# A mixture-of-experts decoder layer: the down matrix loaded ahead of the next gate matrix

### What does this kernel compute?

```python
def expert_block(args):
    xb, e = args                      # 128 token rows, an expert
    a = xb @ w_gate[e]                # (128, 1024) @ (1024, 512)
    bb = xb @ w_up[e]                 # (128, 1024) @ (1024, 512)
    return (jax.nn.silu(a) * bb) @ w_down[e]   # (128, 512) @ (512, 1024)
...
y = zeros.at[buf_tok].add(y_rows * buf_w[:, None])
```

### What was edited?

SyncE's loop over the experts issues the two loads of down (i-1) first and then those of gate (i) and up (i). Before, those of down (i-1) stood between gate (i) and up (i). Each load keeps its wait for its own buffer; nothing on the other engines changes.

```diff
             def further(i):
-                x.load(sp, i, i, (0,))
                 x.load(sp, i - 1, i - 1, (2,))
-                x.load(sp, i, i, (1,))
+                x.load(sp, i, i, (0, 1))
 
             x.load(sp, 1, 1, (0, 1))
             with sp.Fori(2, E) as i:
                 further(i)
             x.load(sp, E - 1, E - 1, (2,))
```

### Where does the old version spend its time?

How to read it: one execution, slowest core, us unless ns; L and a number is a source line. 1 busy time by engine, 2 the same in 40 slices (tenths; PEclk the granted TensorE clock), 3 DMA queues, 4 the chain that set the end, 5 groups by cost and what they waited for, 6 DMA issues and landing times. The chain is left out here.

```text
span 1393.1 us, 18124 instructions
## 1 busy us (share of the span) xinstructions
PE 1319.0 (95%) x6426; PEld 1078.5 (77%) x6426; DVE 826.6 (59%) x1010; ACT 716.2 (51%) x805; POOL 343.8 (25%) x180
## 2 busy tenths in 40 slices
PE   8999999999998888999997999999999999999994
PEld 5778888888788885887886688887777777777783
DVE  4401111612156665454356688988888888889883
ACT  5412111122277663112435477777777777777772
POOL 0200000000055600000000433434455454445511
PEclk9999999999999999999998999999999999999997
DMA  5232111224141203346435699999999999999992
GB/s 228 84 106 69 45 59 46 83 90 142 46 124 32 53 26 113 105 124 205 145 136 193 239 356 371 364 371 367 361 360 365 367 365 377 366 354 361 358 326 58
DMA packets 96656, 290.46 MB, mean 208 GB/s; under 512 B 38880, under 2 KB 41440, under 8 KB 72032
## 3 DMA queue, kind: packets, MB, share of 16 engines
q1 hardware_dynamic: 81632, 262.54, 52.3%
q0 software_dynamic: 9216, 16.81, 4.8%
q10 hardware_dynamic: 5760, 10.49, 2.0%
HBM read 267.72 MB, written 38.83 MB: 220 GB/s over the span
## 5 line engine op out<-in xcount | busy, mean ns | idle before, releaser
L1692 DVE TENSOR_TENSOR moe_w_lo<-raw_early,moe_w_hi 128x2048 fp32r<-128x2048 f32 x128 | 292.6, 2295 | 54.0 <-ACT moe_w_hi L1688 53.9
L1688 ACT CAST moe_w_hi<-raw_early 128x2048 fp32r<-128x2048 f32 x128 | 243.5, 1908 | 62.8 <-DMA raw_early<-in_w_exp_gate_dram 42.2
L175 DVE TENSOR_TENSOR w_in_lo<-w_in_raw,w_in_hi 128x1024 f32 (+1 forms) x26 | 31.9, 1226 | 226.2 <-ACT w_in_hi L165 224.8
L1692 DVE TENSOR_TENSOR moe_w_lo<-raw_late,moe_w_hi 128x2048 fp32r<-128x2048 f32 x64 | 146.2, 2284 | 19.5 <-ACT moe_w_hi L1688 19.5
L114 PE MATMUL proj_acc_ps<-w_in_hi,h_hi 128*128 (+1 forms) x384 | 149.6, 390 | 0.0
L115 PE MATMUL proj_acc_ps<-w_in_hi,h_lo 128*128 (+1 forms) x384 | 149.4, 389 | 0.0
L116 PE MATMUL proj_acc_ps<-w_in_lo,h_hi 128*128 (+1 forms) x384 | 149.4, 389 | 0.0
L1688 ACT CAST moe_w_hi<-raw_late 128x2048 fp32r<-128x2048 f32 x64 | 122.2, 1910 | 0.0
L1662 POOL DMA_INDIRECT out_dram<-moe_y,moe_out_row_of x32 | 61.3, 1917 | 205.2 <-ACT moe_y L1759 205.2
L114 PE MATMUL moe_gate_ps<-moe_w_hi,moe_xt_hi 128*128 128x512 f32 x256 | 105.5, 412 | 3.9 <-DVE moe_gate_rows L1969 2.2
L114 PE MATMUL moe_y_ps<-moe_w_hi,moe_ht_hi 128*128 128x512 f32 x256 | 102.0, 398 | 2.1 <-DVE moe_ht_lo L1739 2.1
(11 more groups left out here) (290 smaller groups left out, 2756.9 us busy)
## 6 DMA issues: line engine op xcount, KB each, us to landing
raw_early<-in_w_exp_gate_dram SPq DMA_DIRECT2D x64, 1024.0 KB, 13.4
raw_early<-in_w_exp_up_dram SPq DMA_DIRECT2D x64, 1024.0 KB, 13.3
raw_late<-in_w_exp_down_dram SPq DMA_DIRECT2D x64, 1024.0 KB, 11.9
w_in_raw<-in_w_in_dram SPq DMA_DIRECT2D x30, 512.0 KB, 3.5
merge_gate<-gates_scratch SPq DMA_DIRECT2D x32, 256.0 KB, 3.2
gates_scratch<-pair_staged ACTq DMA_DIRECT2D x24, 256.0 KB, 2.1
norm_x<-in_x_dram SPq DMA_DIRECT2D x8, 512.0 KB, 10.4
out_x<-in_x_dram SPq DMA_DIRECT2D x8, 512.0 KB, 6.0
```

The source lines that it names most:

```text
L175: eng.tensor_tensor(self.lo[:, c % 2, q * self.SL:(q + 1) * self.SL, :], self.raw[:, q % 2] if raw is None else raw, self.hi[:, c % 2, q * ...
L1688: self.nc.scalar.copy(self.w_hi[:, h, :], self.raw[h]).then_inc(self.w_hi_done[h], 1)
L1692: eng.tensor_tensor(self.w_lo[:, h, :], self.raw[h], self.w_hi[:, h, :].bitcast(F32), ALU.subtract).then_inc(self.w_lo_done[h], 1)
```

### What were the times without the change?

| what | value |
|---|---|
| median of three runs | 1398.51 us |
| profiled execution, its time and its span | 1395.14 us, 1393.1 us |
| mean granted TensorE clock | 0.982 |
| TensorE / VectorE / ScalarE / GpSimd busy, share of the span | 95% / 59% / 51% / 25% |
| moved by DMA | 290.46 MB |
| cast of a half on ScalarE (L1688), mean | 1908 ns |
| subtraction for a half on VectorE (L1692), mean | 2295 ns |
| `silu` (L1713) of one expert, and of the next, starts at | 1000.51, 1019.74 us |

### Faster or slower?

The changed kernel took 1562.54 us, the median of four runs (1549.9 to 1567.9), beside 1399.33 us for the kernel before (1397.78 to 1407.78).

The account below looks back on a forecast made before the run. The prediction took the DMA engines and TensorE as both full; the change closes a loop of 21.1 to 22.4 us in place of 19.2, over 30 turns 57 to 96 us more: 1470 us, range 1432 to 1500.

Parts of the forecast that it names:

- What bounds the stage: Expert stage: DMA engines at 1.01 of their time and TensorE at 97.8 of 100 us are both full before the change.
- The idle time of the DMA engines: Expert stage after the change: the DMA engines idle 2 to 3 us in each turn of the loop.
- The direction: Whole kernel: slower by over 0.2%, chance 0.92; faster by over 0.2%, chance 0.03.
- The other outcome: DMA queue: so much outstanding that the engines never run dry and order is worth nothing; stays at 1398 us; within 0.2%, 0.05.
- The loop: Expert stage: down buffer free, four loads, second gate half's cast and subtraction, product, first down half's subtraction: 21.1 to 22.4 us.
- The base: Expert stage before the change: one expert takes 19.2 us, from 1000.51 to 1019.74.
- The clock: TensorE in the expert stage: waits for the gate matrix after the change; no size given for it.

### Why the prediction missed

**What was measured, and its cause.** The change made the kernel 163 us slower (1562.54 against 1399.33 us). The main cause: the change takes the head start from the load of the first gate half. The load is now issued only after the second half of the down matrix has been subtracted from, and behind that half's own reload. The next second down half in turn waits, through the program order of ScalarE, VectorE and TensorE, for the gate half. One turn of this loop sets the expert's time: 23.81 us in place of 18.60. Leaving gate as late but putting it ahead of the down reloads brought the kernel to 1433.97 us; releasing gate's first half from the second down half and its reload, to 1442.94 us; giving gate's first half its old place and holding back only the second, to 1424.96 us.

**The sum, split by runs.** Being held until both down buffers are free, with gate in the lead, costs 34 us (1433.97 against 1400.24). Standing behind the down reloads, at the full clock in both kernels, costs 89 us more (1523.41 with gate behind and 12 matmuls more per expert to keep TensorE busy, against 1433.97): about 2.8 us per expert (22.46 against 19.68 us), of which some 2.3 are a longer way from issue to cast (7.55 against 5.30 us in one turn of each) and 0.5 the issue of the down load ahead. Filling TensorE's gap gives back the last 39 us (1562.54 against 1523.41): some 31 of it (30 turns of 1.02 us, an estimate from the mean stretch from gate cast to the cast of the transposes, 10.68 against 9.66 us) is the fallen clock; the rest lies in a shorter way from issue to cast (7.56 in place of 7.99 us), whose cause stays open. The split holds for this order of removal; the parts need not add up in another.

**What bounds the stage: right.** Before the change the stage ran at a DMA share of 1.01 and TensorE at 97.8 of 100 us, with each load issued as its buffer came free. That nothing is gained by moving the down loads, and that the stage would leave both bounds, was forecast and came true: 0.78 and 82.4. The idle time of the DMA engines, forecast as 2 to 3 us a turn, is about 5 (22% of 23.8).

**The direction: right.** The other outcome, a queue so full that order is worth nothing, did not come. The DMA engines did run dry (share 0.78 in place of 1.01).

**The loop: wrong path.** The prediction started it at the first down half's free buffer, let four transfers pass (11.5 to 12.8 us) and closed it over the second gate half, the hidden product and the subtraction of the first down half: 21.1 to 22.4 us. But the first gate half waits in SyncE's order for the *second* down buffer, and it is this half that ScalarE waits for; the second gate half was cast without a wait in the turn read. Once the first gate half is there, the second one's cast and subtraction and the hidden product do follow, as in the prediction, but then the transposes of the hidden rows, their cast, and the cast and the subtraction of the second down half. At the full clock that path is the 22.6 us of one turn from gate cast to gate cast (1135.41 to 1158.00 with TensorE kept busy): 15.0 us on the engines and in the issue of the down load, 7.55 from the gate issue to the cast. The prediction had 7.6 us for engines and 13.5 to 14.8 for loads. That its 22.4 us lie so near is chance.

A run bears this out. With down and gate halves issued in turn, the same four loads stood behind the same first free buffer, the second gate half last, and an expert took 20.03 us, less than the 21.1 of the sum. The rows of the kernel before already show the later start of the loop. The prediction put the down buffers free some 7 us after the gate issue, at 1017.18 against 1010.36, but the row of 1017.18 holds both down issues and lasts 3.67 us, to 1020.85, so the second buffer came free some 10 us after.

**The base: mis-sized.** The expert before was read from one pair of silu instructions, 19.23 us apart. Over 31 experts it is 18.60. That alone hid 0.6 us per expert, or 19 us.

**The clock: left out.** The prediction saw TensorE wait for the gate matrix and gave that no price. After standing idle for 5.0 us it ran the first gate matmuls at the lower level, 1.2 GHz (granted clock 0.50). The profile after, a matmul on TensorE and the stretch around it:

```profile
1154.17 0.80 PE L114 MATMUL moe_gate_ps<-moe_w_hi,moe_xt_hi 128*128 128x512 f32 x1 [4.98 <-DVE moe_xt_lo L1682]
```

```profile
1154.00:1158.00 4.00, 3.83 (x9) 3.06 (x10) 3.71 (x4) 2.18 (x2) 3.16 (x3) 0.50 0.43 76
```

Those matmuls stand ahead of the transposes in TensorE's order. Slowed, they end after the hidden product, and so enter the loop: they lengthen the stretch from gate cast to the cast of the transposes by 1.0 us a turn on average. "TensorE: Matmul & The Clock Gate" of the Trainium skill, Part 1, states that the clock is throttled by default and that activity releases it, with two states, 1.2 and 2.4 GHz. The trace agrees: the row shows 0.50 after the gap, and with the gap filled the stretch from 900 to 1300 us shows 1.00 throughout.

**The place in the queue: not priced as such.** A load that went out right behind a down half was cast from 7.55 us after its issue; one that led, after 5.30. "DMA: Bandwidth & Descriptors" of the Trainium skill, Queues, rings and completion order, states that each DMA engine consumes the descriptors of its ring in their order; these two numbers agree with that.

**In numbers:** with measured parts in place of the prediction's, the base of 18.60 and the path of 22.6 us, the sum is 31 x 4.0 = 124 us; the gap that the filling matmuls closed adds 39. That makes 163.

### What carries over to other kernels?

With one buffer per tile and loads issued by one engine in program order, try first the order of issue in which the buffers come free: here it was the fastest of the five tried (1400 us, against 1425 to 1563). If that is also the order of use, a swap holds the early loads back until a late buffer is free and can close a loop through every engine. Find that loop by following the buffer whose wait now stands in front, not the one that is freed first, and take the base period as a mean over many turns. If a bound resource gets gaps of several microseconds, price TensorE's clock after the gap as well when its work lies in the loop.

### What did the runs show of the hardware?

- Work whose result nobody uses made the kernel faster: 12 matmuls per expert in TensorE's idle time took it from 1562.54 to 1523.41 us, with the granted clock from 0.92 to 1.00 in the stretch of 900 to 1300 us.
- Loads landed faster while the kernel was slower: 9.0 against 13.4 us for a gate half. A short time to landing was no sign here that the loads were well placed.
- Holding back the gate loads cost 34 us as long as they led the queue, against 163 where they stood behind the down loads (123 with the clock kept up).
